# Pairing the two sequences' query tiles from opposite ends in the attention pass, and compressing both sequences at the end of the first pass

### What is the reference?

```python
def compress(t, pos_emb, w1, b1, w2):
    # t: (B,G,S,dk); blocks of 32 tokens at stride 16 -> 127 blocks per sequence
    ...
    return jax.nn.gelu(blocks @ w1 + b1) @ w2

# queries t0..: softmax over compressed blocks, top 8 of the 64-token blocks by importance,
# softmax over those (causal), softmax over the last 512 keys (causal); gated sum of the three
s = einsum('bgrtd,bgcd->bgrtc', qh, kcmp) * scale        # compressed
imp = einsum('bgrtc,cj->bgtj', p_cmp, overlap)           # importance of each block
_, sel_idx = lax.top_k(imp, 8)
...
o = gt[0] * o_cmp + gt[1] * o_sel + gt[2] * o_win
x = x + (sigmoid(ga) * y_a + sigmoid(gb) * y_b) @ w_out
x = x + conv_ffn(rmsnorm(x, norm_ffn), ...)
```

### Which lines change?

Attention tile `n` now holds one 128-token block of each sequence: block `15-n` of the second sequence first, block `n` of the first sequence after it. The number of pairs of a tile becomes 46 to 54 (46 in tiles 0 and 15, 54 in tiles 4 to 11), and the sum stays 824. Loads and stores of a tile of 256 tokens become two of 128 tokens each. The keys and values of both sequences are loaded at the start of pass B, ahead of the second tile's hidden state. The compression of the second sequence leaves tile 3 and comes at the end of pass A; its input takes the place of the first sequence's in the same buffers, and the retention output products of the last tile stand between the two compressions. In pass B 8 chunks of up-projection weights are loaded ahead instead of 12, and pass F loads 14 instead of 10 at its start. Evictions of the query projections are now half on ScalarE and half on VectorE in every tile.

```diff
@@ end of pass A, order
         order += [("pos", t, k, nch) for k in range(2) for nch in range(2)]
-        order += [("rot", t, 1)] + [("ya", t, cc) for cc in range(4)]
-        order += [("hid", t, k, nch) for k in range(2) for nch in range(2)] + [("cmp", t, 0), ("cmp", t, 1)]
+        for s in range(NSEQ):
+            order += [("hid", t, s, k, nch) for k in range(2) for nch in range(2)] + [("cmp", t, s, k) for k in range(2)]
+            if s == 0:
+                order += [("rot", t, 1)] + [("ya", t, cc) for cc in range(4)]
@@ pass A, DMA queue
+                elif lab in (("hid", NTL - 1, 0, 1, 0), ("rot", NTL - 1, 1)):
+                    k = 0 if kind == "hid" else 1
+                    sp.wait_ge(s_gen, gi[("hid", NTL - 1, 0, k, 1)])
+                    for b2 in range(2):
+                        sp.wait_ge(s_kv[b2], 48 * (NTL // 2))
+                    self.load_cr(eng, 1, k)
@@ which queries a tile holds
+    def at(self, n, sub):
+        s, i = ((1, 15 - n), (0, n))[sub]
+        return s, i, 16 * s + i
+
     def qev(self, n, rr):
 
-        return ("qea" if n == 0 or (n - 1) % TPS < 4 else "qev", n, rr)
+        return ("qea" if rr == 0 else "qev", n, rr)
@@ pass B, order, and everywhere that a block's number is used
-                i = 2 * (n % TPS) + sub
+                i = self.at(n, sub)[1]
...
-            if n == 3:
-                end.append(compress())
-                waiting.append((("ldw", 8), "SP", 0.0, [("hid", 1, 1, 1, 1)]))
-            if n == TPS:
-                waiting.append((("ldw", 12), "SP", 0.0, [("A",) + p for p in self.pairs[TPS - 1]]))
+            if 4 <= n < 8:
+                waiting.append((("ldw", n), "SP", 0.0, []))
@@ pass B, DMA queue
-            eng.dma_start(out=hTs[0][:], in_=self.hT_scr[:, :, 0:TT]).then_inc(s_h[0], 16)
+            def halves(dst, scr, n, sem):
+                for sub in range(2):
+                    c0 = self.at(n, sub)[2] * 128
+                    eng.dma_start(out=dst[:, :, sub * 128:(sub + 1) * 128], in_=scr[:, :, c0:c0 + 128]).then_inc(sem, 16)
+            ...
+            halves(hTs[0], self.hT_scr, 0, s_h[0])
...
-            for g in range(2):
-                load_keys(0, g, KWT, 3)
-                load_keys(0, g, KST, 2)
-            load_values(0, VW1, self.vw_scr)
-            load_values(0, VS1, self.vs_scr)
-            eng.dma_start(out=hTs[1][:], in_=self.hT_scr[:, :, TT:2 * TT]).then_inc(s_h[1], 16)
+            for s in (1, 0):
+                for g in range(2):
+                    load_keys(s, g, KWT, 3)
+                    load_keys(s, g, KST, 2)
+                load_values(s, VW1, self.vw_scr)
+                load_values(s, VS1, self.vs_scr)
+            halves(hTs[1], self.hT_scr, 1, s_h[1])
+            eng.dma_start(out=wgb[:].rearrange("p k n -> p (k n)"), in_=self.wgb_scr).then_inc(s_wb, 16)
+            eng.dma_start(out=wout[:].rearrange("p k n -> p (k n)"), in_=self.wout_scr).then_inc(s_wb, 16)
...
-                elif lab in (("ldx", 1, 0), ("ldx", 1, 1)):
-                    self.load_cr(eng, 1, lab[2])
-                elif kind == "ldx" and n in (3, 4):
-                    load_keys(1, lab[2], (KWT, KST)[n - 3], 6 - n)
-                elif lab == ("ldx", 5, 0):
-                    load_values(1, VW1, self.vw_scr)
...
@@ pass F, DMA queue
-            for fc in range(12, NFC):
+            for fc in range(8, NFC):
                 eng.dma_start(out=wups[fc], in_=self.wup_scr[fc]).then_inc(self.s_wf[fc], 16)
```

More of the change, by code:

```diff
@@ L196, in build @@
             self.w_c, self.n_load = 36, 53
-            self.s_cr, self.s_kc, self.s_w1, self.s_wn = self.sem("cr"), self.sem("kc"), self.sem("w1"), self.sem("wn")
+            self.s_kc, self.s_w1, self.s_wn = self.sem("kc"), self.sem("w1"), self.sem("wn")
+            self.s_cr = [[self.sem(f"cr{s}{k}") for k in range(2)] for s in range(NSEQ)]
             with contextlib.ExitStack() as st2, nc.psum_tensor("psbA", [128, 1024], BF16) as self.psb:
@@ L238, in load_cr @@
             src = src[:, s * S_LEN:(s + 1) * S_LEN]
-            eng.dma_start(out=self.CR[k][0:64, g, :], in_=src).then_inc(self.s_cr, 16)
+            eng.dma_start(out=self.CR[k][0:64, g, :], in_=src).then_inc(self.s_cr[s][k], 16)
             eng.dma_start(out=self.CR[k][64:128, g, :].rearrange("p (t x) -> p t x", t=TPS)[:, :, 0:240],
-                          in_=src.rearrange("p (t x) -> p t x", t=TPS)[:, :, 16:256]).then_inc(self.s_cr, 16)
+                          in_=src.rearrange("p (t x) -> p t x", t=TPS)[:, :, 16:256]).then_inc(self.s_cr[s][k], 16)
     def hidden(self, eng, bank, k, nch, pairs):
@@ L473, in pe_body @@
                 elif kind == "hid":
-                    k, nch = lab[2], lab[3]
+                    s, k, nch = lab[2:]
                     bank = gen_bank(lab)
-                    pe.wait_ge(self.s_cr, 128)
+                    pe.wait_ge(self.s_cr[s][k], 64)
                     self.hidden(eng, bank, k, nch, range(16)).then_inc(s_gen, 1)
                 elif kind == "cmp":
-                    k = lab[2]
+                    s, k = lab[2:]
                     bank = gen_bank(lab)
                     self.landed(pe, self.w_c + 4)
-                    pe.wait_ge(s_ga, gen_act[gi[("hid", t, k, 1)]])
+                    pe.wait_ge(s_ga, gen_act[gi[("hid", t, s, k, 1)]])
                     for g in range(2):
@@ L586, in act_body @@
                 elif kind == "hid":
-                    k, nch = lab[2], lab[3]
+                    s, k, nch = lab[2:]
                     act.wait_ge(s_gd, gen_dve[gi[("pos", t, k, 1)]])
+                    if s == 1:
+                        act.wait_ge(s_gen, gi[("cmp", t, 0, k)])
                     eng.activation(out=hidT[k][:, nch, :, :], in_=bank[:, 0:256].rearrange("p (g c) -> p g c", g=2)[:, :, 0:127], func=AF.Gelu_apprx_tanh, bias=self.cb1[k][:, nch:nch + 1]).then_inc(s_ga, 1)
                 elif kind == "cmp":
-                    k = lab[2]
+                    s, k = lab[2:]
                     act.wait_ge(self.s_kc, 128)
@@ L594, in act_body @@
                         if k == 0:
-                            ins = eng.copy(out=self.KCM[0][g][g * 64:(g + 1) * 64, 0:127], in_=bank[g * 64:(g + 1) * 64, 0:127])
+                            ins = eng.copy(out=self.KCM[s][g][g * 64:(g + 1) * 64, 0:127], in_=bank[g * 64:(g + 1) * 64, 0:127])
                         else:
-                            ins = eng.copy(out=self.VCO[0][g][0:127, 0:64], in_=bank[0:127, g * 64:(g + 1) * 64])
+                            ins = eng.copy(out=self.VCO[s][g][0:127, 0:64], in_=bank[0:127, g * 64:(g + 1) * 64])
                     ins.then_inc(s_ga, 1)
@@ L998, in epilogue @@
             return [gb, e]
[L1000 to L1007, removed]
         self.plist, self.dlist = [], []
@@ L1138, in q_ready @@
             def q_ready(n):
-                pe.wait_ge(s_qa[n % 2], 32 * (n // 2 + 1))
+                pe.wait_ge(s_qa[n % 2], 64 * (n // 2 + 1))
                 for rr in range(2):
@@ L1156, in pe_body @@
                     pe.wait_ge(self.s_wn, 32)
-                    pe.wait_ge(s_h[n % 3], 16 * (n // 3 + 1))
+                    pe.wait_ge(s_h[n % 3], 32 * (n // 3 + 1))
                     for kc in range(8):
@@ L1170, in pe_body @@
                         ins.then_inc(s_gen, 1)
[L1171 to L1181, removed]
-                    for g in range(2):
[L1183 to L1188, removed]
                 elif kind == "c_score":
                     sub, g = lab[2], lab[3]
-                    s, i = n // TPS, 2 * (n % TPS) + sub
+                    s, i, _ = self.at(n, sub)
                     nb = min(127, 8 * i + 8)
@@ L1221, in pe_body @@
                     _, _, sub, g, sel, j = lab
-                    s = n // TPS
+                    s = self.at(n, sub)[0]
                     p = pi[lab]
@@ L1278, in act_body @@
                     sub, g = lab[2], lab[3]
[L1279 removed]
+                    nb = min(127, 8 * self.at(n, sub)[1] + 8)
                     src = ("c_score",) + lab[1:]
@@ L1294, in act_body @@
                         ins = eng.copy(out=QTs[n % 2][g][QROW[g], 2 * rr:2 * rr + 2, :], in_=bank[QROW[g], :].rearrange("p (a n) -> p a n", a=2))
[L1295 to L1312, removed]
                     ins.then_inc(s_ga, 1)
@@ L1375, in dve_body @@
                     bank3 = gen[(gs[src] - 1) % 3][:, :].rearrange("p (h d) -> p h d", h=8)
-                    dve.settle(eng.tensor_tensor(out=rdc[sub][:, 8:16], in0=SG[:, 2 * n + sub, 0:8], in1=rdc[sub][:, 0:8], op=ALU.mult))
+                    dve.settle(eng.tensor_tensor(out=rdc[sub][:, 8:16], in0=SG[:, self.at(n, sub)[2], 0:8], in1=rdc[sub][:, 0:8], op=ALU.mult))
                     dve.wait_ge(s_gen, ge[src])
@@ L1421, in dve_body @@
                     dve.settle(eng.reciprocal(out=rd[:], in_=psv3[:, :, 64]))
```

(51 more changed lines are left out.)

18 lines of the change are left out of this document (4 added, 14 removed).

### What did one profiled run look like?

One profiled execution on the slowest core, in us unless ns is written; L12 is line 12 of the kernel. 1 busy time (PEld: TensorE's weight loads), 2 busy tenths in 40 slices (PEclk: granted clock), 3 DMA queues, 4 the chain that ended last, 5 costly groups with the idle time before them and its releaser, 6 DMA issues. The chain is left out here.

```text
span 2715.6 us, 61603 instructions; the slowest of 8 cores (2704.9 to 2715.6 us)
## 1 busy us (share of the span) xinstructions
PE 2450.6 (90%) x21248; PEld 1792.4 (66%) x21248; DVE 1416.2 (52%) x3172; ACT 1371.5 (51%) x3192; POOL 367.9 (14%) x538
## 2 busy tenths in 40 slices
PE   5799998999997388999989899689999999999998
PEld 3667767767766256666556566467777777777776
DVE  1444444444444455555555655245666555666555
ACT  2445444445442256767646678435555445555444
POOL 2111112111000022122312222100000000000000
PEclk9899999999998689999989999899999999999999
DMA  9965865655414431431221211340110000110000
GB/s 170 124 109 73 101 104 76 94 92 90 91 33 121 148 78 56 141 93 48 87 87 56 79 57 41 119 147 32 58 38 32 33 32 32 54 42 33 32 32 32
DMA packets 193808, 203.47 MB, mean 75 GB/s; under 512 B 66497, under 2 KB 161345, under 8 KB 192480
## 3 DMA queue, kind: packets, MB, share of 16 engines
q1 hardware_dynamic: 119696, 161.66, 19.7%
q0 software_dynamic: 73808, 37.87, 13.5%
HBM read 180.70 MB, written 82.35 MB: 97 GB/s over the span
## 5 line engine op out<-in xcount | busy, mean ns | idle before, releaser
L1323 ACT ACTIVATE s_pe<-psf 128x512 bf16<-128x512 f32 x824 | 439.9, 604 | 216.9 <-PE psf L1229 139.8
L1678 PE MATMUL psf<-s_wdn,s_uT 128*128 128x512 bf16 x1408 | 311.4, 379 | 0.0
L1678 PEld LDWEIGHTS psf<-s_wdn,s_uT 128*128 128x128 bf16 x1408 | 136.5, 98 | 155.6
L423 PE MATMUL psf<-s_AR,s_hTA 128*128 128x512 bf16 x1024 | 233.2, 379 | 0.0
L1751 DVE SCALAR_TENSOR_TENSOR s_t<-psf,s_cw,s_t 128x256 f32<-128x256 f32 x352 | 169.2, 481 | 103.6 <-ACT s_t L1709 100.1
L1666 PE MATMUL psf<-s_hTF,s_AR 128*128 128x256 bf16 x1536 | 200.8, 274 | 9.7 <-DVE s_uT L1759 8.4
L1716 ACT ACTIVATE s_ge<-s_t,s_cb 128x256 f32<-128x256 f32 x352 | 178.7, 508 | 50.7 <-DVE s_t L1752 50.0
L1670 PE MATMUL psf<-s_hTF,s_AR 128*128 128x256 bf16 x1536 | 200.8, 274 | 0.0
L1752 DVE SCALAR_TENSOR_TENSOR s_t<-psf,s_cw,s_t 128x256 f32<-128x256 f32 x352 | 170.1, 483 | 37.1 <-DVE s_t L1751 0.5
L1706 ACT COPY psf<-s_halo 128x2 f32<-128x2 f32 x308 | 50.2, 163 | 264.9 <-PE psf L1666 262.0
L445 PE MATMUL psf<-s_roT,s_wro 128*128 128x256 bf16 x1024 | 136.3, 296 | 51.8 <-DVE s_roT L705 51.8
(11 more groups left out here) (186 smaller groups left out, 4614.2 us busy)
## 6 DMA issues: line engine op xcount, KB each, us to landing
s_xt<-x SPq DMA_DIRECT2D x64, 512.0 KB, 6.4
x_scr<-s_xt SPq DMA_DIRECT2D x32, 512.0 KB, 3.0
s_xt<-x_scr SPq DMA_DIRECT2D x32, 512.0 KB, 5.4
out<-s_osb SPq DMA_DIRECT2D x32, 512.0 KB, 3.0
wup_scr<-w_up POOLq DMA_DIRECT2D x16, 704.0 KB, 18.2
hT_scr<-s_hTA SPq DMA_DIRECT2D x16, 512.0 KB, 13.0
ma_scr<-s_maT SPq DMA_DIRECT2D x16, 512.0 KB, 9.4
s_hTB<-hT_scr SPq DMA_DIRECT2D x16, 512.0 KB, 3.9
```

The lines of the kernel that those rows point to most:

```text
L423: ins = eng.matmul(bank[:, :], lhsT=hTs[b][:, kc, cs], rhs=wr[:, kc, col:col + 512], start=(kc == 0), stop=(kc == 7))
L1323: eng.activation(out=pe_[(p - 1) % 6][:], in_=scb[(p - 1) % 3][:, :], func=AF.Exp, scale=0.125).then_inc(s_exp, 1)
L1678: ins = eng.matmul(pd[:, :], lhsT=uT[:, fc, sub * 128:(sub + 1) * 128], rhs=wdn[:, fc, half * 512:(half + 1) * 512], start=(fc == 0), stop ...
```

### What were the times without the change?

| | before |
|---|---|
| time, median of 3 runs | 2717.36 us (2716.56 to 2718.0) |
| profiled execution, time of the slowest core | 2717.15 us |
| its span (slowest core, core 0) | 2715.6 us |
| spans of the eight cores | 2704.9 to 2715.6 us |
| PE busy, matmuls | 2450.6 us (90%), 21248 |
| DVE busy | 1416.2 us (52%) |
| ACT busy | 1371.5 us (51%) |
| POOL busy | 367.9 us (14%) |
| granted TensorE clock, mean of a core | 0.956 to 0.959 |

### Did it help?

The kernel now needs 1.2% more time.

The changed kernel takes 2750.72 us (median of 4 executions) against 2717.68 us for the kernel before on the same chip: a ratio of 1.0121, 95% interval 1.0107 to 1.0135, so 33 us slower where 35 us faster was forecast.

What follows compares the result with a forecast made beforehand. Pass B was taken as bound by TensorE where there is enough to weave. Terms -18 -12 -10 -9 +12 +6 gave -31 us, taken as -35 for the clock: 2682 us, between 2652 and 2706.

Steps and rivals of the forecast that it cites:

- 18 in the middle: Middle of pass B: the thin tiles' 407 matmuls in 60 us would take 42 us at 9.8 per us, saving 18 us.
- 12 at the start: Start of pass B: 204 matmuls in 40 us are worth 21 us; of the 19 us between, 12 were counted as gain.
- 10 of waits for selections: Pass B outside the other two stretches: TensorE's 44.1 us of waits for block selections, 17 times, would shrink by 10 us.
- the rate of an even tile: Pass B: 9.8 matmuls per us, from 978 in 100 us in tiles of 50 to 66 pairs, applied to thin tiles' matmuls.
- The large tiles: Pass B, 82-pair tiles: no engine is full there, so little is won back by thinning them out.
- The compression left tile 3: Pass B, tile 3: moving one sequence's compression out takes 9 us from the pass.
- Ahead of the attention pass: Pass A ends 12 us later, an estimate: the moved compression at a lowered clock, plus its last GELU and copies.
- four more weight chunks at its start: Start of pass F: 2.1 MB more at 251 GB/s is 8 us, of which 6 us were counted as loss.
- The prediction's case for 2730 us: First tile, compression reload and feed-forward weights stall PE some 20 us each, even tiles wait at every selection; slower: chance 0.09.

### Why was the prediction wrong?

The kernel became 33 us slower (2717.7 to 2750.7 us, ratio 1.0121) where 35 us faster was forecast. It issues the same matmuls; of the 32.6 us between the profiled spans, 8 lie ahead of the attention pass, 18 in it and 7 in and ahead of the feed-forward pass. The forecast had the attention pass 49 us shorter, 40 of them from even tiles: 18 in the middle, 12 at the start and 10 of waits for selections. None of the 40 came.

**The main cause.** Even tiles gain nothing under this static order (a loss of about 6 us as they were made), because it puts both block selections of the next tile at the very end of a tile, where no pairs of score and value products are left to run meanwhile. Before, the tiles of 74 and 82 pairs had pairs left behind the selections and ran at up to 10.4 matmuls per us at full clock; now nearly all tiles have about 54 pairs, and TensorE idles 4 to 8 us in nearly every one and drops once to half clock. It waits 50.4 us for selections (44.1 before), and the clock cost after 1050 us rises from 25.6 to 40.8 us. Shown by experiment: with the loads at the start mended, taking the next tile's selection sooner, with all work unchanged, brought the paired kernel from 2733.2 to 2690.2 us, waits for selections from 50.4 to 9.8 us and the lost clock after 1050 us from 40.8 to 12.0 us. The shifted kernel was timed once, but all eight of its cores ran the pass in 811 to 815 us, against 853 to 857 before the shift.

**Where the 33 us of loss come from.** On one chip the kernel before took 2715.1 us, the changed kernel with its first loads reordered 2733.2 us, and with the pairing undone as well 2727.4 us. So of the 33 us about 15 to 17 are the order of the loads at the start, about 6 the pairing and some 12 the rest of the change. The last two are not cleanly apart: the kernel with the pairing undone had a wait of 8.0 us for the third tile's hidden state that the paired one did not have.

**What the pairing is worth.** The shift of the selections alone left the kernel before nearly where it was (2715.1 to 2713.3 us, timed once), as half of what it saved came back as waits for masked exponentials and for GpSimd. With the shift in both, the whole change with mended loads is 23 us faster than the kernel before. The pairing's own share in that was not measured.

**The step that failed: the rate of an even tile.** The forecast took 9.8 matmuls per us from a stretch whose tiles have 50 to 66 pairs and multiplied the thin tiles' matmuls by it. A tile of 54 pairs runs at 476 matmuls in 51 us, 9.3 per us, and the large tiles had to come down to that rate too. By the trace of the kernel before, its two thin tiles in the middle issued 693 matmuls in 95 us; at 9.3 per us they take 20 us less. But the three largest tiles of the first sequence and those of 58 to 74 pairs of the second issued 3232 in 318 us; at 9.3 per us these take 29 us more. The 9.8 came out only when the order was shifted (5778 matmuls in 590 us). A rate is not a property of the stage alone: here it depended on how much was left to issue when the longest chain ended, and that is what the change altered.

**The large tiles.** The forecast said that little is won back by thinning them. Something is lost by it. Before, a tile of 42 pairs took 46.6 us and one of 74 pairs 52.5 us (from selection to selection): 32 pairs more for 6 us, about 0.2 us each. In a dense stretch one pair takes TensorE 0.34 us (a score product every 0.34 us in the timeline). Pairs were cheap in the large tiles since they filled time in which TensorE would have idled. A cost curve that is nearly flat leaves little for evening out; its small slope should have been read from the tiles' lengths before anything was summed.

**The waits for selections.** Ten us less were forecast, 6 us more came. It was right that thin tiles waited longest: of the 44.1 us, 22 lay in the four tiles of 12 and 28 pairs. But six tiles of 42 to 58 pairs still waited 13 us together, and only those of 66 to 82 were nearly free, 4 us in five. Evening out made every tile one of the middle kind, at 3.0 us each. Moreover it isn't one wait: with TensorE given a constant selection and VectorE's work and the order unchanged, the paired kernel gained 21 us, and of the 50.4 us of waits 34 came back as waits for masked exponentials that stand behind the selection on VectorE. The Trainium skill, page "TensorE: Matmul & The Clock Gate", says in its section "Architectural detail: the array is 16× 32×32, not 1× 128×128" that VectorE's queue is a strict FIFO; the run agrees, with those waits rising from 23.3 to 57.0 us when nothing but the semaphore on TensorE was gone.

**The start of the pass.** Twelve us of gain were forecast and about 17 us lost. It was seen that the second tile's hidden state would land behind both sequences' keys, but it was priced as a small discount. It held TensorE for 10.9 us, and the position rows of the second tile, behind 4 MB of weights in the same queue, for another 7.3 us, with the clock low around them. With these loads moved ahead and nothing else changed the time fell from 2750.7 to 2733.2 us, and the pass was 17 us shorter.

**What was right.** The compression left tile 3: that tile takes 49.0 us without it and 58.8 with it, 10 us where 9 were forecast. Ahead of the attention pass 8 us were added, 12 were forecast. The feed-forward pass with four more weight chunks at its start became 5.2 us longer, and its start 1.8 us, 6 were forecast. Together these terms came to 5 us of loss where 9 were forecast; the error does not lie in them.

**The slower side as named.** The prediction's case for 2730 us had the even tiles still waiting at every selection, and stalls of some 20 us each at the first tile, at the compression's reload and in the feed-forward pass. The waits and the first tile's stall (10.9 and 7.3 us) are what happened; the other two places cost 8 and 7 us. The chance of 0.09 was far too low, because the gain had been counted from a rate rather than from where in the order the chain ends.

### What carries over to other kernels?

Before evening out tiles, plot a tile's time against its size; where the curve is flat there is little to gain, and the large tiles may be what hides a fixed chain. Look in the static order at what is still to be issued when the longest chain of a tile ends, and move the chain before changing the tiles: here the change with the chain moved and its loads mended was 25 us faster than the kernel before, the even tiles as first made cost about 6 and the move alone gave 2. When loads are gathered at a stage's start, sort them by who needs them first: here 16 KB of position rows behind 4 MB of weights held TensorE for 7.3 us.

### What did the runs show that was not expected?

Taking away a wait of 50.4 us gave back 21 us, as 34 us of it reappeared behind another instruction of the same in-order engine; moving the chain instead gave 43 us. And the stall at a tile's end was paid twice: TensorE stood idle 7.4 us within 9, and was granted half clock for about 5 us after it (eight products of 256 columns in 1.91 us, then 1.04 us). After 1050 us the lost clock, counted over idle stretches too, was 40.8 us beside 80.8 us of idle time, and with the selections moved ahead 12.0 beside 53.9 us.
